# Gate units of branch a as Tanh between the scores; u and zb units after the vb branch

### Which function is being tuned?

```python
h = rmsnorm(x, norm_g) @ w_in     # q, k, v, q_idx, w_idx, k_idx, z_a, u, v_b, z_b, g_a, g_b
# A: indexer scores, the 256 best causal keys of each query, softmax attention over them -> o_a
u = gelu(u); vn = layernorm(gelu(v_b), ln_g, ln_b)
o_b = u * (tril(w_s[g]) @ vn + b_s[g])          # per chunk of 128 positions and group g
y_a = (o_a * silu(z_a)) @ w_proj_a
y_b = (o_b * silu(z_b)) @ w_proj_b
mix = sigmoid(g_a) * y_a + sigmoid(g_b) * y_b   # g_a, g_b: 2048 columns each
y = rmsnorm(x + mix @ w_out, norm_f_g)
```

### What does the change do?

The 16 units between the scores become those of g_a, stored as tanh(g_a / 2) in float32 (gspill, 8 MB); sigmoid(g) = (tanh(g / 2) + 1) / 2 is finished on VectorE in the merge. The 16 units of u and zb run behind the vb branch, straight into their places in SBUF. A round of the merge is then a branch-a product, a g_b unit and a branch-b product, with banks of their own for the two products. The dummy Exp stays only in attention blocks 0 and 7, and the dummy ahead of score blocks is gone. Weight, w_proj and w_out loads are put in another order.

```diff
-    spill = nc.dram_tensor("spill", [24, 128, TOK], BF16).ap()
+    gspill = nc.dram_tensor("gspill", [16, 128, TOK], F32).ap()
+    zspill = nc.dram_tensor("zspill", [8, 128, TOK], BF16).ap()
...
     def unit_block(f):
-        return (FM_U + f, FM_ZB + f - 8, FM_ZA + f - 16)[f // 8]
+        return FM_G + 2 * f if f < FILLS else FM_ZA + f - FILLS
+
+    def late_block(m):
+        return (FM_U + m, FM_ZB + m - 8)[m // 8] if m < 16 else FM_G + 2 * (m - 16) + 1
...
 # sp_program
+        for cb in range(16):
+            if cb < 2:
+                sp.wait_ge(gm_dve.sem, gm_dve.at((OWN - 1, "vn")))
+            else:
+                sp.wait_ge(mix_dve.sem, mix_dve.at(("g", 2 * (cb - 2))))
+            sp.dma_start(out=ga[cb % 2], in_=gspill[cb]).then_inc(in_ga[cb % 2].sem, in_ga[cb % 2].up(cb))
...
 # pool_program
+        for m in range(3, 19):
+            load_w(wbuf4, late_block(m), NG + m)
+            if m in (5, 6):
+                load_wp(m - 5)
+        for cb in range(16):
...
+            if cb < 15:
+                load_wp(2 * cb + 2)
+            if cb >= 1 and early:
+                load_wo(*early.pop(0))
+            if 19 + cb < 32:
+                load_w(wbuf4, late_block(19 + cb), NG + 19 + cb)
+            if cb < 15:
+                load_wp(2 * cb + 3)
+            if cb >= 1 and early:
+                load_wo(*early.pop(0))
...
 # pe_program
-        pe.wait_ge(gm_act.sem, gm_act.at((OWN - 2, "gv")))
-        proj(wbuf4, NG, 0, 48, sbank=4)
-        vb_mix(OWN - 2)
-        vb_mix(OWN - 1)
-        for m in range(32):
...
+        def branch(q):
+            cb, br = q // 2, q % 2
...
+            bk = (4, 2)[br]
+            pe.wait_ge(in_wp[q % 2].sem, in_wp[q % 2].at(q))
+            if q == 0:
+                pe.wait_ge(gm_act.sem, gm_act.at("zbTs"))
+                pe.wait_ge(gm_dve.sem, gm_dve.at("oaz"))
+                pe.wait_ge(gm_dve.sem, gm_dve.at((OWN - 1, "ob", 1)))
+            elif q == 1:
+                pe.wait_ge(proj_act.sem, proj_act.at(NG + 15))
+                pe.wait_ge(gm_dve.sem, gm_dve.at("obz"))
             else:
+                pe.wait_ge(mix_dve.sem, mix_dve.at(("g", q - 2)))
...
+        late_unit(0)
+        vb_mix(OWN - 2)
+        late_unit(1)
+        vb_mix(OWN - 1)
+        for m in range(2, 16):
+            late_unit(m)
+        for cb in range(16):
+            branch(2 * cb)
+            late_unit(16 + cb)
+            branch(2 * cb + 1)
...
 # act_program: exps(i), unit_out(f, hf), idx_block(i)
-            act.activation(out=tbl[:, i:i + 1], in_=epsc[:, 0:1], func=AF.Exp)
+            if i in (0, OWN - 1):
+                act.activation(out=tbl[:, i:i + 1], in_=epsc[:, 0:1], func=AF.Exp)
...
+            if f < FILLS:
+                if f >= 1:
+                    act.wait_ge(out_sp[hf].sem, out_sp[hf].at((f - 1, hf)))
+                act.activation(out=stgf[hf], in_=ps[unit_banks(f)[hf]][:, 0:512], func=AF.Tanh, scale=0.5).then_inc(
+                    fill_act.sem, fill_act.up((f, hf)))
+                return
...
-            if units[i]:
-                act.activation(out=tbl[:, 8 + i:9 + i], in_=epsc[:, 0:1], func=unit_func(first_unit[i]))
...
 # act_program, behind the vb branch
+        for m in range(16):
+            n, cb = NG + m, m % 8
+            dst3, func = (uT3, AF.Gelu) if m < 8 else (zbT3, AF.Silu)
+            act.wait_ge(proj_pe.sem, proj_pe.at(n))
+            for hf in range(2):
+                ins = act.activation(out=dst3[:, cb, hf * 512:(hf + 1) * 512], in_=ps[2 * (m % 2) + hf][:, 0:512], func=func)
+            ins.then_inc(proj_act.sem, proj_act.up(n))
...
 # dve_program, merge: branch a
+                ins = dve.scalar_tensor_tensor(out=ftmp[:, cols], in0=ga[cb % 2][:, cols], scalar=1.0, in1=ps[4 + hf][:, 0:512], op0=ALU.add, op1=ALU.mult)
...
+                ins = dve.scalar_tensor_tensor(out=mixT3[:, cb, cols], in0=ftmp[:, cols], scalar=0.5, in1=ftmp2[:, cols], op0=ALU.mult, op1=ALU.add)
```

More of the change, by code:

```diff
@@ L270, in emit @@
     stg = [buf(150.5, 2 * KB), buf(160.5, 2 * KB)]
+    stgf = [b.bitcast(F32) for b in stg]
     Rb = [buf(162.5 + i * 2, 2 * KB) for i in range(4)]
@@ L304, in emit @@
     ftmp2 = buf(174.5, 4 * KB, F32)
-    gts = [ftmp, ftmp2]
+    ga = [gbc[:, 0:1024], gbc[:, 1024:2048]]
     junkv = buf(178.5, 2 * KB)
@@ L370, in emit @@
     out_sp = [sig("out_sp%d" % i, 16) for i in range(2)]
-    in_z = [sig("in_z%d" % i, 16) for i in range(3)]
+    in_z = sig("in_z", 16)
+    in_ga = [sig("in_ga%d" % i, 16) for i in range(2)]
     gm_pe = sig("gm_pe")
@@ L435, in emit @@
     tail_unit = EARLY + sum(units)
+    FILLS, TAIL = 16, 8
+    assert tail_unit == FILLS
     def unit_block(f):
-        return (FM_U + f, FM_ZB + f - 8, FM_ZA + f - 16)[f // 8]
+        return FM_G + 2 * f if f < FILLS else FM_ZA + f - FILLS
+    def late_block(m):
+        return (FM_U + m, FM_ZB + m - 8)[m // 8] if m < 16 else FM_G + 2 * (m - 16) + 1
     def unit_banks(f):
@@ L488, in sp_program @@
         sp.dma_start(out=kis_o, in_=ksv[:, 512:640]).then_inc(out_s.sem, out_s.up("kis"))
-        for f in range(24):
+        for f in range(FILLS):
+            for hf in range(2):
+                sp.wait_ge(fill_act.sem, fill_act.at((f, hf)))
+                sp.dma_start(out=gspill[f][:, hf * 512:(hf + 1) * 512], in_=stgf[hf]).then_inc(out_sp[hf].sem, out_sp[hf].up((f, hf)))
+        for f in range(FILLS, FILLS + TAIL):
             sp.wait_ge(fill_act.sem, fill_act.at((f, 1)))
-            sp.dma_start(out=spill[f], in_=stg[f % 2]).then_inc(out_sp[f % 2].sem, out_sp[f % 2].up(f))
+            sp.dma_start(out=zspill[f - FILLS], in_=stg[f % 2]).then_inc(out_sp[f % 2].sem, out_sp[f % 2].up(f))
         sp.wait_ge(mask_dve.sem, mask_dve.at(OWN - 1))
@@ L496, in sp_program @@
         sp.wait_ge(out_sp[1].sem, out_sp[1].at(23))
-        sp.dma_start(out=zaT3, in_=spill[16:24].rearrange("f p t -> p f t")).then_inc(in_z[0].sem, in_z[0].up(0))
+        sp.dma_start(out=zaT3, in_=zspill.rearrange("f p t -> p f t")).then_inc(in_z.sem, in_z.up(0))
         sp.dma_start(out=gbc[:, 0:1024], in_=ln_g_d.partition_broadcast(128)).then_inc(in_const[1].sem, in_const[1].up("lng"))
@@ L630, in pool_program @@
             if q8 == 0:
-                load_w(wbuf4, FM_G, NG)
+                load_w(wbuf4, late_block(0), NG)
                 pool.wait_ge(proj_pe.sem, proj_pe.at(NF + 23))
@@ L648, in pool_program @@
                 pool.wait_ge(gm_pe.sem, gm_pe.at("obsT"))
-                load_w(wbuf4, FM_G + cb, NG + cb)
+                load_w(wbuf4, late_block(cb), NG + cb)
         def load_wo(gi, q4):
@@ L654, in pool_program, with load_wp @@
         early = [(gi, q4) for gi in (0, 2, 3) for q4 in range(4)] + [(1, q4) for q4 in range(3)]
[L655 to L662, removed]
+        def load_wp(q):
+            if q >= 2:
+                pool.wait_ge(br_pe.sem, br_pe.at(q - 2))
+            pool.dma_start(out=wpbuf[q % 2], in_=(wpa_d if q % 2 == 0 else wpb_d)[q // 2]).then_inc(in_wp[q % 2].sem, in_wp[q % 2].up(q))
+        for m in range(3, 19):
[3 more added lines that the diff above has]
+        for cb in range(16):
+            if cb == 1:
                 pool.wait_ge(gm_dve.sem, gm_dve.at("obT"))
                 pool.wait_ge(gm_pe.sem, gm_pe.at(("vb", 7)))
-            if n >= 3 and n - 3 < len(early):
-                load_wo(*early[n - 3])
+            if cb < 15:
[8 more added lines that the diff above has]
+                load_wo(*early.pop(0))
+        assert not early
         pool.wait_ge(br_pe.sem, br_pe.at(30))
@@ L1116, in pe_program, with late_unit @@
                 vb_mix(i - 2)
-        pe.wait_ge(gm_act.sem, gm_act.at((OWN - 2, "gv")))
-        proj(wbuf4, NG, 0, 48, sbank=4)
-        vb_mix(OWN - 2)
-        vb_mix(OWN - 1)
-        for m in range(32):
[L1122 to L1126, removed]
+        def late_unit(m):
+            if m < 2:
+                pe.wait_ge(gm_act.sem, gm_act.at((OWN - 2 + m, "gv")))
+            elif m <= 16:
+                pe.wait_ge(proj_act.sem, proj_act.at(NG + m - 2))
+            else:
+                pe.wait_ge(proj_act.sem, proj_act.at(NG + m - 1))
+            if m == 16:
                 pe.wait_ge(gm_dve.sem, gm_dve.at((OWN - 1, "ob", 0)))
-            if m >= 1:
-                proj(wbuf4, n, 2 * br, (48 if br == 0 else 64) + cb)
-            w3 = v3(wpbuf[m % 2], 8)
+            proj(wbuf4, NG + m, 2 * (m % 2) if m < 16 else 0, 48 + m, sbank=(4, 5)[m // 8] if m < 16 else 6)
+        def branch(q):
+            cb, br = q // 2, q % 2
+            w3 = v3(wpbuf[q % 2], 8)
             src3, srhs = (oaT3, oazTs) if br == 0 else (obT3, obzTs)
-            pe.wait_ge(in_wp[m % 2].sem, in_wp[m % 2].at(m))
-            if m == 0:
-                pe.wait_ge(gm_act.sem, gm_act.at("g0"))
+            bk = (4, 2)[br]
+            pe.wait_ge(in_wp[q % 2].sem, in_wp[q % 2].at(q))
+            if q == 0:
+                pe.wait_ge(gm_act.sem, gm_act.at("zbTs"))
```

(93 more changed lines are left out.)

2 lines of the change are left out of this document (removed).

### What did one profiled run look like?

One profiled execution on the slowest core, in us unless ns is written; L12 is line 12 of the kernel. 1 busy time (PEld: TensorE's weight loads), 2 busy tenths in 40 slices (PEclk: granted clock), 3 DMA queues, 4 the chain that ended last, 5 costly groups with the idle time before them and its releaser, 6 DMA issues.

```text
span 1636.6 us, 29707 instructions; the slowest of 8 cores (1630.9 to 1636.6 us)
## 1 busy us (share of the span) xinstructions
PE 1520.8 (93%) x10786; PEld 751.1 (46%) x10786; DVE 866.1 (53%) x1472; ACT 762.6 (47%) x1160; POOL 157.3 (10%) x313
## 2 busy tenths in 40 slices
PE   5899989999987889989999999999999999999997
PEld 2566645544533343425344355454444444444443
DVE  3877720125777888887968688526611111111334
ACT  3766613100258788998889883473211011011112
POOL 1222231000010000000000000101111110110000
PEclk9999999999999899999999999999999999999999
DMA  8988646333142010110211213952276674433442
GB/s 179 284 257 252 195 98 117 65 66 63 28 78 39 1 21 20 21 27 13 40 21 21 39 21 61 163 166 63 34 128 118 117 121 78 78 66 51 164 165 110
DMA packets 41534, 149.30 MB, mean 91 GB/s; under 512 B 5657, under 2 KB 6188, under 8 KB 35119
## 3 DMA queue, kind: packets, MB, share of 16 engines
q0 software_dynamic: 28032, 89.68, 29.6%
q1 hardware_dynamic: 13362, 57.72, 11.3%
HBM read 192.97 MB, written 25.18 MB: 133 GB/s over the span
## 4 chain that ended last, share of the span: by engine, by line
PE 83%; ACT 6%; DVE 4%; issue 3%; DMA 3%; POOL 0%; DVEq 0%; ACTq 0%; POOLq 0%; SPq 0%
PE psall L853 25%; PE psall L928 10%; PE psall L1143 7%; PE psall L893 7%; PE psall L1156 7%; PE psall L715 6%; PE psall L1079 3%; PE psall L1019 3%; PE psall L1002 3%; PE psall L1003 3%; PE psall L909 3%; ACT arena L1275 2%; DVE arena L1748 2%; ACT arena L1292 2%; DMA arena<-wkvki 2%
## 5 line engine op out<-in xcount | busy, mean ns | idle before, releaser
L853 PE MATMUL psall<-arena 128*128 128x512 bf16 x1824 | 439.1, 377 | 1.3 <-DVE arena L1522 1.3
L1748 DVE TENSOR_SCALAR_CACHE_REDUCE arena<-arena 128x512 uint8<-128x512 f32 (+7 forms) x128 | 334.2, 2611 | 14.2
L1275 ACT ACTIVATE arena<-psall 128x1024 bf16<-128x1024 f32 x288 | 281.5, 1027 | 34.3 <-PE psall L893 33.9
L928 PE MATMUL psall<-arena 128*128 128x512 bf16 x768 | 206.8, 381 | 0.8 <-DMA arena<-wfm 0.8
L893 PE MATMUL psall<-arena 128*128 128x512 bf16 x576 | 174.1, 386 | 28.6 <-ACT arena L1275 26.0
L1895 DVE TENSOR_TENSOR arena<-psall,arena 128x512 f32<-128x512 f32 x64 | 41.2, 685 | 274.7 <-PE psall L1144 274.7
L1292 ACT ACTIVATE arena<-psall 128x512 bf16<-128x512 f32 x288 | 169.2, 597 | 25.7 <-PE psall L1003 9.5
L1387 ACT ACTIVATE arena<-psall 128x512 f32<-128x512 f32 x32 | 19.1, 597 | 309.7 <-PE psall L860 309.7
L715 PE MATMUL psall<-arena 128*128 128x512 bf16 x512 | 145.3, 384 | 13.5 <-ACT arena L1210 9.7
L853 PEld LDWEIGHTS psall<-arena 128*128 128x128 bf16 x1824 | 114.2, 96 | 93.3 <-issue 1.8
L860 PE MATMUL psall<-arena 128*128 128x1 bf16 x891 | 147.2, 165 | 0.0
(11 more groups left out here) (299 smaller groups left out, 1703.5 us busy)
## 6 DMA issues: line engine op xcount, KB each, us to landing
arena<-x_all SPq DMA_DIRECT2D x40, 1024.0 KB, 8.0
arena<-wfm POOLq DMA_DIRECT2D x80, 512.0 KB, 6.6
arena<-wout POOLq DMA_DIRECT2D x16, 512.0 KB, 7.8
y_own<-arena POOLq DMA_DIRECT2D x8, 1024.0 KB, 4.6
spill<-arena SPq DMA_DIRECT2D x24, 256.0 KB, 5.2
arena<-spill SPq DMA_DIRECT2D x3, 2048.0 KB, 17.2
knew<-arena POOLq DMA_DIRECT2D x32, 128.0 KB, 5.7
vnew<-arena POOLq DMA_DIRECT2D x32, 128.0 KB, 6.6
```

The lines of the kernel that those rows point to most:

```text
L853: pe.matmul(ps[pa + hf][:, 0:512], lhsT=w3[:, c, :], rhs=hT3[:, c, hf * 512:(hf + 1) * 512], start=(c == 0), stop=(c == 15))
L928: pe.matmul(ps[banks[hf]][:, 0:512], lhsT=w3[:, c, :], rhs=hT3[:, c, hf * 512:(hf + 1) * 512], start=(c == 0), stop=(c == 15))
L1275: act.activation(out=Rb[n % 4], in_=psall[:, pa * 512:(pa + 2) * 512], func=AF.Relu).then_inc(idx_act.sem, idx_act.up(n))
L1748: v = done(dve.tensor_scalar(out=jnk3[:, 0:span], in0=accs[i % 2][:, 0:span], scalar1=TC[:, k:k + 1], scalar2=None, op0=ALU.is_ge, op1=ALU ...
```

### What were the times without the change?

| | |
|---|---|
| time, median of 3 runs | 1636.63 us (1635.02 to 1640.07) |
| profiled execution, own time | 1637.74 us |
| its span (slowest core) | 1636.6 us; the eight cores 1630.9 to 1636.6 us |
| PE / DVE / ACT / POOL busy | 1520.8 / 866.1 / 762.6 / 157.3 us |
| chain that ended last | PE 83%, ACT 6%, DVE 4%, issue 3%, DMA 3% |
| mean granted TensorE clock, core 4 | 0.977 |
| DMA moved | 149.30 MB; HBM read 192.97 MB, written 25.18 MB |

### Faster or slower?

Faster: a run takes 0.57% less time than it did.

The changed kernel takes 1630.86 us (median of 7 runs, lowest 1629.91), the kernel before, in runs on the same chips, 1638.69 us (lowest 1635.02). The ratio is 0.9943 with a 95% interval of 0.9916 to 0.9971: faster by 0.57%, between 0.3 and 0.8%. One of the 7 runs took 1864.39 us because four cores of the chip ran at a lower clock; it is left out of the ratio. The profiled execution took 1630.86 us, its span is 1629.6 us on the slowest core and 1621.9 to 1629.6 us over the eight. TensorE is busy for 1517.6 us (1520.8 before), ScalarE for 743.6 us (762.6), VectorE for 868.1 us (866.1). The chain that ended last has ScalarE at 4% instead of 6%.

A forecast was written before the change was run, and what follows sets the result against it. TensorE was busy for 93% of the span, so only its waits could shorten the kernel. Gains of 5, 2.5 and 1.5 us (9 us), against losses including 1.5 and 1 us, net 7 us: 1629.5 us, range 1622 to 1636.

The forecast's parts named there:

- The loads ahead of the exponentials: At attention starts, the load delays the first exponential: about 1.2 us each, six times, counted as 5 us gain.
- The loads ahead of the score blocks: At score block starts, of TensorE's 1.17 us wait 0.4 us is given back, seven times, 2.5 us gain.
- The loads inside a block and at the last units: Loads inside a block and at the last fill: removing them adds 1.5 us gain.
- The float32 store of the gate units: Doubled spill traffic, counted among what could crowd the w_proj loads in the merge; no time of its own.
- The wait of the first branch product for the last Silu halves: Behind the vb branch, the first branch product now waits for the last two Silu halves: about 1.5 us loss.
- The waits it replaces: Waits at the end of the vb branch, to be replaced by a shorter wait; no size given.
- The way to a slower kernel: In the merge, crowded w_proj loads stall TensorE about 1 us in each of 16 rounds: 1645 us; chance of slower 0.10.
- VectorE was to take back 1 us: In the score stretches, VectorE, busy for most of them, may absorb 1 us of the gain.

The follow-up runs named there:

- the Tanh part: Kernel before with its 16 fill units through Tanh and dummy switches left out except Exp in attention blocks 0 and 7; 1628.81 us, ratio 0.9944.

### Why was the prediction right?

Each core alternates score blocks, which end with ScalarE's copies of finished scores, and attention blocks, which begin with exponentials on ScalarE; behind the last of them come the vb branch and the merge. Block numbers are those of the kernel's loops, and a switch is a dummy operation that loads a function set ahead of a block.

The time lies in the predicted range, and the gain has the cause that was named: ScalarE's loads of function sets, 22 before and 8 after, which stood in front of work that TensorE waits for. In the kernel before, changing only the functions of the 16 units to Tanh and leaving the switches out gave 8.9 us (1628.8 against 1637.7 us, ratio 0.9944). The changed kernel with a switch put back ahead of every block took 1635.7 us, only 2.0 us less than the kernel before (ratio 0.9975, with an interval that reaches 1). The full change measured 7.8 us by the medians (ratio 0.9943), against 7 us forecast. That the sum came so close is in part luck: some of its terms had the wrong size, and the errors cancelled.

- The loads ahead of the exponentials were to give 5 us, at about 1.2 us each in attention blocks 3 to 6. The sum is right and its parts are not. On core 3 TensorE's waits for the first exponential of attention blocks 4, 5 and 6 were 1.35, 1.64 and 1.81 us, 4.8 us in all, and none over 0.3 us is left in these blocks. Block 3 had a wait of 0.46 us, and nothing was gained there: from the last score copy of block 2 to the first of block 5 the cores take 162.2 us before and 163.1 us after. Measured as stretches, between two kernels that both lack the load inside block 5, leaving the switches out made attention blocks 4, 5 and 6 shorter by 1.8, 0.8 and 1.5 us (the last together with the loads at the last units).
- The loads ahead of the score blocks were to give 0.4 us each in seven blocks, put at 2.5 us (0.4 times 7 is 2.8). That is too much. In blocks 5 and 6 TensorE's wait went from 1.17 to 0.89 us on core 3, and in block 7 it stayed at 1.17 us. At the head of block 1 the missing load was worth more, 1.3 us, but the load of Tanh now falls in front of that block's last unit half and costs 1.4 us.
- The loads inside a block and at the last units were put at 1.5 us: the term that was mis-sized most. With the one load inside score block 5 taken out of the kernel before, that block is 1.2 us shorter and the stretch behind it, attention block 4, 2.0 us. The load of 1.28 us made a wait of 1.81 us one of 3.09 us, and behind it TensorE ran for 6.8 us at 1.2 GHz on the mean of the cores; with the load out that is 0.4 us. The prediction priced the wait and not the clock behind it.
- The float32 store of the gate units was weighed for its DMA traffic only. It has one buffer per half, so ScalarE waited 7.0 us for the store of the first early unit, and attention block 0 started late: with the values kept in bfloat16 in two buffers the cores reach the vb branch 2.6 us sooner. This loss was not in the sum.
- The wait of the first branch product for the last Silu halves was put at 1.5 us and measured 1.61 us. The waits it replaces were 1.87 us (0.72, 0.21 and 0.94 us), so the two nearly cancel. The prediction named them without a number: its other terms give 6.5 us (9 less 1.5 less 1), and 7 leaves half a microsecond for them. What was missed is that behind the old waits seven of eight cores ran 3.4 us at half clock, and none does now; the stretch is 2.1 us shorter.
- The way to a slower kernel, w_proj loads crowded out in the merge, did not happen. TensorE is busy for 226.00 of 226.00 us there at a DMA share of 0.78.
- VectorE was to take back 1 us. The size fits, the cause is only partly shown. TensorE's waits for VectorE's normalisation grew from 9.0 to 10.3 us on the mean of the cores, but with VectorE's threshold search cut from 16 to 12 steps the Tanh part still gained 8.6 us (8.9 us with 16). What else holds the early blocks is the load in front of the last unit half of score block 1 (a wait of 3.04 instead of 1.76 us) and the half clock behind it.

The Trainium skill, page "ScalarE: Activation LUTs", section "What ACT_TABLE_LOAD costs", gives 1283 ns for the load and about 1380 ns for a drain, some 2.66 us a switch. The trace agrees on the 1283 ns but shows no drain. At attention block 4 on core 4 of the kernel before, the load starts as the copy ends and the dummy starts as the load ends:

```profile
733.94 0.59 ACT L1312 COPY arena<-psall 128x512 f32<-128x512 f32 x1 [0.16 <-PE psall L909]
734.54 1.28 ACT L1279 ACT_TABLE_LOAD   x1
735.84 0.20 ACT L1279 ACTIVATE arena<-arena 128x1 f32<-128x1 f32 x1
```

So here a switch takes 1.3 us, and the measurement decides.

### What carries over to other kernels?

Look for activations that share a function set before hiding the switches: a Sigmoid written as Tanh can live with Exp. Price a load by the wait it makes longer at that place and the clock behind that wait, not by its length: taking out the one load in front of a block's last hand-over was worth 3.2 us, and taking out the loads of attention blocks 1 to 3 nothing that shows. When a dummy switch goes, ask where the load goes instead: here one landed in front of a hand-over and cost 1.4 us. And when a store gets twice the bytes, count its buffers at the place where two stores come closest together, and not only its bandwidth.

### What did the runs show of the hardware?

In these traces TensorE falls to 1.2 GHz behind three waits as short as 0.72, 0.21 and 0.94 us, and where it falls differs between kernels and between cores of one kernel. What a stretch costs at the low clock can be read from cores of the same kernel. In the kernel before, score block 6 takes 57.8 to 57.9 us on the seven cores with 3.4 us at half clock and 56.2 us on core 5, which has none; the merge, from its first product to the product with w_out, takes 345.0 to 345.1 us on those seven and 343.7 us on core 5.

Two windows of core 3 of the kernel before, at and behind these three waits at the end of the vb branch (busy us of PE, PEld, DVE, ACT, POOL, then PEclk, DMA share, GB/s):

```profile
1164.00:1168.00 4.00, 2.12 (x18) 1.06 (x16) 3.67 (x6) 2.35 (x4) 0.00 (x0) 0.89 0.22 39
1168.00:1172.00 4.00, 4.00 (x20) 1.64 (x19) 3.90 (x8) 0.00 (x0) 0.00 (x0) 0.69 0.00 0
```

The kernel before with only the 16 units changed to Tanh and the switches left out has the same three waits there, within 0.01 us, on core 3:

```profile
1156.00:1160.00 4.00, 2.12 (x23) 1.28 (x22) 3.22 (x6) 2.43 (x4) 0.00 (x0) 1.00 0.26 49
1160.00:1164.00 4.00, 4.00 (x28) 1.89 (x27) 4.00 (x8) 0.00 (x0) 0.26 (x1) 1.00 0.00 0
```

Its clock stays at 1.00 (2.4 GHz) on all eight cores, and that is its 1.2 us behind the vb projection. So the same waits are followed by half clock in one case and not in the other; the runs do not show what decides it. It is not chance alone: in the three kernels traced with the old Gelu and Silu units and the old merge, 19 of 24 cores fall to half clock there, in the two with the Tanh units and the old merge none of 16. For the changed kernel it means that 1.2 us of its 2.1 us behind the vb projection come without the new order of the late work, and only the other 0.9 us can come from it.

Score block 6 is 1.3 us shorter with 3.0 us less at half clock. This goes with the switches: in the four kernels that have them, 26 of 32 cores fall to half clock in that block for about 3.4 us, and in the four without them no core of 32 is there for more than 0.5 us.

The Trainium skill, page "TensorE: Matmul & The Clock Gate", Part 1, calls the number of matmuls at the low clock at the start of a kernel run-variable. No kernel was traced twice here, so the traces cannot show it stretch by stretch; the mean granted clock of core 3 lies between 0.978 and 0.987 over 35 runs of the kernel before that took under 1642 us, so from run to run it does vary.
